# A gated DeltaNet and short-convolution trunk: two rings of two PSUM banks, projection units in two halves, and a new order of all engines

## What was changed

`take` no longer hands out four banks in one turn. Projection and gate units take banks 0 and 1 in turn, and all other pooled products (`css`, `row`, `kk`, `e`, `g`, `tr`, `ks`, `yt`) take banks 2 and 5 in turn. The two halves of a unit (four matmuls each, over half of the contraction) were called one behind the other; now other calls of TensorE stand between them in most places. The lists of calls of TensorE, ScalarE, VectorE and GpSimd are written anew: each has the same calls per pass, in another order and with the pass cut at another place, so that some calls move from `w0` to `w1`, `w1` to `w2` or `w2` to `w3`. `x0` gets one more wait, since it can now stand ahead of the last level of the solve before. `out_weights` is called one pass later, and the gate weights of the last group are still asked for at the head of pass 10, where GpSimd waits for the 32nd gate unit, which TensorE now computes in that same pass. The functions called are otherwise the same.

```diff
@@ -174,12 +174,14 @@
 
 
         GB = {}
-        turns = [0]
+        turns = {"units": 0, "short": 0}
+        BANKS = {"units": (0, 1), "short": (2, 5)}
 
         def take(e, key):
-            x = turns[0]
-            turns[0] += 1
-            b, pos = POOLED[x % len(POOLED)], x // len(POOLED)
+            pool = "units" if key[0] in ("c", "z") else "short"
+            x = turns[pool]
+            turns[pool] += 1
+            b, pos = BANKS[pool][x % 2], x // 2
             GB[key] = (b, pos)
             if pos:
                 e.wait_ge(S(f"gf{b}"), pos)
...
@@ -318,6 +320,8 @@
                 m.then_inc(S("tr_mm"), 1)
 
             def x0(n):
+                if n > 0:
+                    e.wait_ge(S("x_up"), 6 * n)
                 e.wait_ge(S("ueven"), n + 1)
                 e.wait_ge(S("u0"), n + 1)
                 for i in range(8):
...
                 w0, w1, w2, w3 = s, s - 1, s - 2, s - 3
+                if 0 <= w2 < NW:
+                    x_lv(2 * w2, 3)
+                if 0 <= w3 < NW:
+                    ytr(2 * w3, 1)
+                if 0 <= w2 < NW:
+                    q_lv(2 * w2, 3)
+                if 0 <= w3 < NW:
+                    z_half(2 * w3 + 1, 1, 0)
+                if 0 <= w2 < NW:
+                    gg(2 * w2, 1)
+                if 0 <= w3 < NW:
+                    s_prod(2 * w3 + 1, 1)
+                if 0 <= w2 < NW:
+                    kk(2 * w2 + 1, 1)
+                if 0 <= w3 < NW:
+                    o_prod(2 * w3 + 1, 1)
+                if 0 <= w2 < NW:
+                    m_lv(2 * w2, 4)
+                    ktr(2 * w2, 0)
+                if 0 <= w3 < NW:
+                    z_half(2 * w3 + 1, 1, 1)
+                if 1 <= w1 < NW:
+                    c_half(8 * w1 + 4, 0)
+                if 0 <= w2 < NW:
+                    x_lv(2 * w2, 4)
+                    q_lv(2 * w2, 4)
+                if 1 <= w1 < NW:
+                    c_half(8 * w1 + 4, 1)
+                    css_one(w1, 0)
+                if 0 <= w2 < NW:
+                    m_lv(2 * w2, 5)
+                if 1 <= w1 < NW:
+                    css_one(w1, 1)
+                if 0 <= w2 < NW:
+                    z_half(2 * w2, 0, 0)
+                    x_lv(2 * w2, 5)
+                    q_lv(2 * w2, 5)
+                    z_half(2 * w2, 0, 1)
+                    x0(2 * w2 + 1)
+                    m_lv(2 * w2, 6)
+                if 1 <= w1 < NW:
+                    css_one(w1, 2)
+                if 0 <= w2 < NW:
+                    ks(2 * w2, 0)
...
                     x_lv(2 * w2 + 1, 4)
                     q_lv(2 * w2 + 1, 4)
-                if 0 <= w1 < NW:
-                    ee(2 * w1, 1, 0)
-                if 0 <= w2 < NW:
-                    ytr(2 * w2, 0)
-                    o_prod(2 * w2, 1)
+                    gg(2 * w2 + 1, 1)
+                    z_half(2 * w2, 1, 1)
                     m_lv(2 * w2 + 1, 5)
-                if 0 <= w1 < NW:
-                    ee(2 * w1, 1, 1)
+                    ks(2 * w2 + 1, 0)
+                if 0 <= w1 < NW:
                     kk(2 * w1, 1)
                 if 0 <= w2 < NW:
-                    ktr(2 * w2 + 1, 1)
+                    z_half(2 * w2 + 1, 0, 0)
                     x_lv(2 * w2 + 1, 5)
                     q_lv(2 * w2 + 1, 5)
-                    z_half(2 * w2 + 1, 0, 0)
                     z_half(2 * w2 + 1, 0, 1)
+                if 1 <= w0 < NW:
+                    c_half(8 * w0, 0)
+                if 0 <= w2 < NW:
                     m_lv(2 * w2 + 1, 6)
-                    ks(2 * w2 + 1, 0)
-                if 1 <= w0 < NW:
-                    c_half(8 * w0, 0)
+                if 0 <= w1 < NW:
+                    ee(2 * w1 + 1, 0, 0)
+                if 1 <= w0 < NW:
                     c_half(8 * w0, 1)
                 if 0 <= w2 < NW:
                     q_lv(2 * w2 + 1, 6)
                 if 0 <= w1 < NW:
-                    ee(2 * w1 + 1, 0, 0)
                     x0(2 * w1)
                     ee(2 * w1 + 1, 0, 1)
+                if 1 <= w0 < NW:
+                    c_half(8 * w0 + 1, 0)
+                if 0 <= w1 < NW:
+                    m_lv(2 * w1, 1)
+                if 0 <= w2 < NW:
+                    ktr(2 * w2 + 1, 1)
+                if 1 <= w0 < NW:
+                    c_half(8 * w0 + 1, 1)
+                if 0 <= w2 < NW:
+                    ytr(2 * w2, 0)
+                if 0 <= w1 < NW:
+                    q_lv(2 * w1, 1)
                 if 0 <= w2 < NW:
...
-                if 0 <= w1 < NW:
-                    kk(2 * w1 + 1, 1)
-                    q_lv(2 * w1, 4)
-                    x_lv(2 * w1, 4)
-                if 1 <= w0 < NW:
-                    c_half(8 * w0 + 4, 0)
-                    c_half(8 * w0 + 4, 1)
-                if 0 <= w1 < NW:
-                    m_lv(2 * w1, 5)
-                    z_half(2 * w1, 0, 0)
-                    z_half(2 * w1, 0, 1)
-                    x_lv(2 * w1, 5)
-                    q_lv(2 * w1, 5)
-                if 0 <= w2 < NW:
-                    ytr(2 * w2 + 1, 0)
-                if 0 <= w1 < NW:
-                    z_half(2 * w1, 1, 0)
-                    z_half(2 * w1, 1, 1)
-                    m_lv(2 * w1, 6)
-                    x0(2 * w1 + 1)
-                    ktr(2 * w1, 1)
...
             for s in range(NW + 3):
                 w0, w1, w2, w3 = s, s - 1, s - 2, s - 3
+                if 0 <= w2 < NW:
+                    eexp(2 * w2 + 1, 1, 0)
+                if 1 <= w1 < NW:
+                    tap3(8 * w1 + 3)
+                if 0 <= w3 < NW:
+                    vcopy(2 * w3 + 1, 1)
+                if 0 <= w2 < NW:
+                    eexp(2 * w2 + 1, 1, 1)
+                if 0 <= w3 < NW:
+                    ycopy(2 * w3, 1)
+                if 0 <= w2 < NW:
+                    x_up(2 * w2, 3)
+                    gexp(2 * w2, 1)
+                if 1 <= w1 < NW:
+                    silu(8 * w1 + 1)
+                    silu(8 * w1 + 2)
+                if 0 <= w3 < NW:
+                    osquare(2 * w3 + 1, 1)
+                if 0 <= w2 < NW:
+                    x_up(2 * w2, 4)
+                if 0 <= w3 < NW:
+                    zsilu(2 * w3 + 1, 1)
+                if 1 <= w1 < NW:
+                    tap3(8 * w1 + 4)
+                if 0 <= w3 < NW:
+                    scopy(2 * w3 + 1, 1)
+                if 1 <= w1 < NW:
+                    silu(8 * w1 + 3)
+                if 0 <= w2 < NW:
...
             for s in range(NW + 3):
                 w0, w1, w2, w3 = s, s - 1, s - 2, s - 3
                 if 0 <= w2 < NW:
-                    masked(2 * w2 + 1, 3)
+                    masked(2 * w2, 3)
+                if 1 <= w1 < NW:
+                    tap(8 * w1 + 2, 0)
+                    tap(8 * w1 + 3, 2)
+                if 0 <= w3 < NW:
+                    yy(2 * w3 + 1, 0)
+                if 0 <= w2 < NW:
+                    u_up(2 * w2, 3)
+                if 1 <= w1 < NW:
+                    tap(8 * w1 + 3, 1)
+                    tap(8 * w1 + 3, 0)
+                if 0 <= w2 < NW:
+                    masked(2 * w2, 4)
+                    prod(2 * w2 + 1, 1, 0)
+                    prod(2 * w2 + 1, 1, 1)
+                    u_up(2 * w2, 4)
+                if 0 <= w3 < NW:
+                    state(2 * w3 + 1, 1)
+                if 0 <= w2 < NW:
+                    masked(2 * w2, 5)
...
             for s in range(NW + 3):
                 w0, w1, w2, w3 = s, s - 1, s - 2, s - 3
                 loads(s)
+                if 0 <= w2 < NW:
+                    resets(2 * w2 + 1)
+                if 0 <= w3 < NW:
+                    decay(2 * w3 + 1, 1)
+                if 1 <= w1 < NW:
+                    carried(8 * w1 + 2)
+                    refill(8 * w1 + 2)
+                if 0 <= w2 < NW:
+                    qdec(2 * w2, 1)
+                if 1 <= w1 < NW:
+                    carried(8 * w1 + 3)
+                    refill(8 * w1 + 3)
+                    square(w1, 1)
+                if 0 <= w2 < NW:
+                    u_zero(2 * w2 + 1)
+                if 1 <= w1 < NW:
+                    square(w1, 2)
+                    square(w1, 3)
+                if 0 <= w2 < NW:
+                    xreset(2 * w2 + 1)
+                if 0 <= w3 < NW:
+                    rscale(2 * w3 + 1, 1)
+                    if w3 == 13:
+                        out_weights()
+                if 0 <= w2 < NW:
+                    kscale(2 * w2, 0)
+                    decay(2 * w2, 0)
+                if 0 <= w1 < NW:
+                    columns(w1)
+                if 1 <= w1 < NW:
+                    carried(8 * w1 + 4)
+                    refill(8 * w1 + 4)
+                if 0 <= w2 < NW:
...
-                if 0 <= w2 < NW:
-                    rscale(2 * w2 + 1, 1)
-                    if w2 == 13:
-                        out_weights()
                 if 0 <= w1 < NW:
                     qdec(2 * w1, 0)
```

(192 more changed lines are left out.)

321 lines of the change are left out of this document (69 added, 252 removed).

## The computation

```python
def gated_deltanet_mixer(h, w_in, conv_w, a_log, dt_bias, norm_w, w_out):
    proj = h @ w_in
    qkv, z, b_logit, a_logit = jnp.split(proj, [...], axis=-1)
    qkv = jax.nn.silu(causal_depthwise_conv(qkv, conv_w))         # width 4
    q, k, v = jnp.split(qkv, [GDN_QK, 2 * GDN_QK], axis=-1)       # 8 k heads, 16 v heads, all of 128
    q, k = l2_normalize(q), l2_normalize(k)                       # each repeated for two v heads
    beta = jax.nn.sigmoid(b_logit)
    g = -jnp.exp(a_log) * jax.nn.softplus(a_logit + dt_bias)
    o = chunked_gated_delta_rule(q, k, v, g, beta)
    o = rms_norm(o, norm_w) * jax.nn.silu(z)
    return o.reshape(bsz, t, GDN_V) @ w_out

def chunked_gated_delta_rule(q, k, v, g, beta):
    ...
    u = lax.linalg.triangular_solve(ia, vb, ...)
    w = lax.linalg.triangular_solve(ia, kb * jnp.exp(g)[..., None], ...)
    ...
    def step(s, xs):
        q_c, k_c, u_c, w_c, qk_c, sd_c = xs
        v_new = u_c - jnp.einsum('bhck,bhkv->bhcv', w_c, s)
        o_c = jnp.einsum('bhck,bhkv->bhcv', q_c, s) + jnp.einsum('bhij,bhjv->bhiv', qk_c, v_new)
        s = s * sd_c[..., None, None] + jnp.einsum('bhck,bhcv->bhkv', k_c, v_new)
        return s, o_c

def short_conv_mixer(h, w_in, conv_w, w_out):
    u, b_gate, c_gate, z = jnp.split(h @ w_in, 4, axis=-1)
    y = b_gate * causal_depthwise_conv(c_gate * u, conv_w)        # width 3
    return (y * jax.nn.silu(z)) @ w_out

def reference(x, ...):                                            # x: (8, 2048, 1024) float32
    for i in range(2):                                            # layer 0: delta rule, layer 1: short conv
        h = rms_norm(x, pre_norm_w[i])
        y = mixer(h, ...)
        x = x + rms_norm(y, post_norm_w[i])
    return x
```

## Baseline

| what | us |
|---|---|
| median of 3 runs | 1710.53 |
| lowest and highest | 1708.63, 1710.6 |
| the profiled execution's own time | 1711.89 |
| its span on the slowest core | 1710.1 |
| spans of the eight cores | 1693.4 to 1710.1 |
| busy on that core: TensorE | 1510.4 |
| busy: VectorE | 1048.6 |
| busy: ScalarE | 1004.7 |
| busy: GpSimd | 950.5 |

### One profiled run, no edit

The page is one execution under the profiler, slowest core; times in us unless marked ns, Lnnn a source line. Parts: engine busy times, 40 slices in busy tenths (PEclk is TensorE's granted clock), DMA queues, the critical chain, the costliest instruction groups (busy, mean ns, idle before and its releaser), DMA issues.

```text
span 1710.1 us, 43162 instructions; the slowest of 8 cores (1693.4 to 1710.1 us)
## 1 busy us (share of the span) xinstructions
PE 1510.4 (88%) x13198; PEld 851.8 (50%) x13372; DVE 1048.6 (61%) x1657; ACT 1004.7 (59%) x2352; POOL 950.5 (56%) x1697
## 2 busy tenths in 40 slices
PE   1658899889999898899997779999999999999997
PEld 1335565556656555565555534444444444444443
DVE  1647888888888888798887525553334443344221
ACT  3657899899999899899998724341111111111211
POOL 5657777787777877687777522223433333333233
PEclk9879999999999999999998878889999999999998
DMA  9233100100000102100006154344442221211242
GB/s 203 85 50 51 20 10 3 27 2 3 2 3 2 27 3 33 21 2 3 2 3 84 19 127 124 111 125 95 79 70 40 35 50 25 50 25 26 86 151 108
DMA packets 33533, 84.74 MB, mean 50 GB/s; under 512 B 3872, under 2 KB 4128, under 8 KB 33312
## 3 DMA queue, kind: packets, MB, share of 16 engines
q0 software_dynamic: 20496, 37.82, 14.1%
q1 hardware_dynamic: 12816, 44.15, 7.9%
HBM read 103.00 MB, written 16.78 MB: 70 GB/s over the span
## 4 chain that ended last, share of the span: by engine, by line
PE 54%; ACT 16%; issue 12%; POOL 7%; DVE 6%; DMA 2%; POOLq 1%; ACTq 1%; SPq 0%; DVEq 0%
PE psum L219 53%; ACT L654 3%; ACT ex L654 3%; DVE cacc L996 3%; ACT X L654 2%; ACT oj L654 2%; PE psum L220 2%; DMA AQ<-x 1%; DMA wn<-pre_norm_w 1%; ACT cacc L654 1%; ACT bv L654 1%; POOL qd L1456 1%; ACT vn L654 1%; ACT yT L654 1%; POOL rk L1390 1%
## 5 line engine op out<-in xcount | busy, mean ns | idle before, releaser
L996 DVE SCALAR_TENSOR_TENSOR cacc<-psum,gcw,cacc 128x512 f32<-128x512 f32 x384 | 283.9, 746 | 36.7 <-ACT cacc L654 25.9
L219 PE MATMUL psum<-yT,scwa 128*128 128x512 bf16 x1003 | 225.3, 384 | 2.9 <-ACT yT L963 1.8
L219 PE MATMUL psum<-yT,gw 128*128 128x512 bf16 x1004 | 221.3, 379 | 1.1
L654 ACT ACTIVATE scrB<-psum 128x512 f32<-128x512 f32 x64 | 38.2, 597 | 290.6 <-PE psum L219 290.6
L219 PE MATMUL psum<-hT,yT 128*128 128x512 bf16 x724 | 189.0, 405 | 8.0 <-ACT ex L654 3.0
L996 DVE SCALAR_TENSOR_TENSOR U<-psum,E_l,U 128x512 bf16<-128x512 f32 x192 | 143.2, 746 | 36.2 <-PE psum L219 34.9
L219 PEld LDWEIGHTS psum<-yT,scwa 128*128 128x128 bf16 x1024 | 101.0, 99 | 125.2 <-issue 15.1
L997 DVE TENSOR_TENSOR sc_cu<-psum,scrA 128x512 f32<-128x512 f32 x64 | 44.3, 692 | 191.3 <-PE psum L219 188.3
L219 PEld LDWEIGHTS psum<-yT,gw 128*128 128x128 bf16 x1024 | 100.3, 98 | 120.7
L997 DVE TENSOR_TENSOR Mb<-psum,mask 128x512 bf16<-128x512 f32 x192 | 131.8, 687 | 34.8 <-PE psum L219 34.1
L996 DVE SCALAR_TENSOR_TENSOR sc_t<-sc_cu,sc_cw,sc_t 128x512 f32<-128x512 f32 x128 | 96.2, 751 | 72.6 <-POOL sc_t L1659 66.0
(11 more groups left out here) (167 smaller groups left out, 3544.7 us busy)
## 6 DMA issues: line engine op xcount, KB each, us to landing
xs<-x SPq DMA_DIRECT2D x16, 512.0 KB, 4.5
scwa<-w_sc POOLq DMA_DIRECT2D x32, 256.0 KB, 6.7
mid<-xs SPq DMA_DIRECT2D x16, 512.0 KB, 5.3
xs<-mid SPq DMA_DIRECT2D x16, 512.0 KB, 3.3
gw<-w_sc POOLq DMA_DIRECT2D x32, 256.0 KB, 6.9
out<-xs SPq DMA_DIRECT2D x16, 512.0 KB, 2.7
AQ<-x SPq DMA_DIRECT2D x8, 512.0 KB, 6.5
yT<-x SPq DMA_DIRECT2D x8, 512.0 KB, 8.0
```

What stands on the lines that cost most here:

```text
L219: mm = lambda out, l, r, start=True, stop=True: e.matmul(out, lhsT=l, rhs=r, start=start, stop=stop)
L654: act = lambda out, i, f, **kw: e.activation(out=out, in_=i, func=f, **kw)
L996: stt = lambda o, a, s, b, op0, op1: e.scalar_tensor_tensor(out=o, in0=a, scalar=s, in1=b, op0=op0, op1=op1)
```

## A guess before measuring

The prediction took ScalarE's 50.2 us per pass as the floor, with slack between in-order queues above it. It summed 1710.5 - 21 + 3 = 1692.5 us and predicted 1693 us, range 1672 to 1725 us.

## On the chip

The kernel now needs 2.7% more time.

| | before | after |
|---|---|---|
| median | 1709.58 us | 1755.52 us |
| lowest | 1699.34 us | 1755.14 us |
| spans of the eight cores, profiled | 1693.4 to 1710.1 us | 1746.2 to 1754.1 us |

The change made the kernel slower: the ratio is 1.0273, with a 95% interval of 1.0246 to 1.0300. One execution of the changed kernel, with a low clock on a whole die, is left out of the ratio (without it the median is 1755.16 us), and so are such executions in all times and ratios of the experiments.

The account below looks back on a forecast made before the run.

Parts of the forecast that it names:

- What bounds the stretch: Pipelined loop, sixteen passes: three engines nearly full, ScalarE's 50.2 us the floor of a 52.9 us pass, the rest queue slack.
- the six table loads per pass: ScalarE in each pass: three switches from Exp to Silu and back in either order, so 7.7 us stay.
- The sum: Sixteen passes: at most 2.7 us each can go, about half expected, 1.3 us each, 21 us; 3 us added elsewhere.
- Halves lie better between the steps of the solve than whole units: TensorE's queue: a 1.5 us half fits the gap of a 0.69 or 0.75 us VectorE step better than a 3.0 us unit.
- Short products no longer queue behind a unit's bank: TensorE's banks in the loop: short products stop waiting for a unit's bank, which three taps hold; no size of its own.
- The strongest way to the other side: Two banks for thirty short products per pass: products wait, each pass grows 1 us, 1728 us; slower given 0.28.
- One-off costs: Prologue with two banks instead of four for eight units, some 2 us; GpSimd's gate wait in pass ten, about 1 us.

## Review

### Why the prediction was wrong

The prediction was 1693 us with a range up to 1725 us; the kernel took 1755.5 us instead of 1709.6.

The main cause of the loss is the order of the calls, which puts waits between engines at fixed places in the pipelined loop; at one more place it is the ring of two banks for the short products (all products of TensorE into the pooled banks but the projection and gate units). Sixteen passes of the same work each pay them: fifteen passes grew from 812.1 to 850.2 us, mean of the cores, while ScalarE's busy time per mean pass stayed at 50 us and VectorE's at 46. The largest single place found is one small product of TensorE, the decay rows (`gg`) of a window's first 128 tokens. With this one call moved ahead by three calls, and rings and halves left alone, fifteen passes took 15.3 us less. Each alone, one short product taken off the bank that is held longest gave 8.7 us, and weight loads of GpSimd moved to where they hold nothing up gave 6.8, and 5.3 more ahead of the passes. With all three together fifteen passes took 822.6 us, so that 27.6 of the 38.1 us were back with the rest of the change in place. The other 10.5 us are open.

Point by point:

- What bounds the stretch. The prediction said that ScalarE, TensorE and VectorE are all nearly full, that ScalarE's 50.2 us per pass is the floor, and that a pass above it consists of slack that in-order queues leave. No run speaks against this, and the six table loads per pass stayed at 7.7 us. But the pass that it was read from, 52.9 us, was a good one: the mean over fifteen was 54.1 us.
- The sum. The prediction took the distance to that floor as something to win, and half of it, 1.3 us per pass, as won. This is the step that failed. No row showed that the new order fits together better; an order of four engines can only be priced by following, for each call, which engine has its input ready when. Read so, the diff shows the failing place: ScalarE's read of the decay rows (`gexp`) stands behind a Silu and so needs a table load, the product that it reads stands on TensorE behind half a unit, and the next but one short product (`ee`) takes the same bank. ScalarE stood 0.98 us, the table took 1.28 us, TensorE stood 1.09 us. Instead of -1.3 us the term measured +2.5 us per pass (38.1 over fifteen).
- A table load behind a wait. At this place ScalarE's load began at 709.71 us, after 0.98 us of waiting for the product, so the switch was added to the wait and not hidden in it. The Trainium skill, page "ScalarE: Activation LUTs", section "What ACT_TABLE_LOAD costs", gives 1283 ns for the load, and the trace has a mean of 1283 ns before and after. It adds a drain for 2.66 us in all; here the Exp that followed began 1.30 us after the load had begun (709.71 to 711.01 us), and where ScalarE did not wait, a load in the same pass began at 731.76 us, 0.02 us after the operation before it had ended. So the measured switch is hardly more than the load, and the measurement decides.
- Halves lie better between the steps of the solve than whole units. In the new order this is right: with the units joined again fifteen passes needed 70.1 us more, 920.3 us. It was taken as a gain over the old order, though, whose calls were placed around whole units, and there it was not tried. The sizes were misread too: eight matmuls of 380 ns overlap, so a unit takes 1.89 us and not 3.0, and a half 1.03 us and not 1.5 (the row of eight in the last fence of this section; four took 1.03 us, from 709.74 us on). The gap that a half was to fill was smaller than thought.
- Short products no longer queue behind a unit's bank. This was right: TensorE's waits for a unit's last tap fell from 8.0 us in 560 to 0.2. But the two banks that remained for thirty short products cost more than that: the sums of squares hold one of them until ScalarE has read them, behind another table load, and the transposes that come two takes later waited 1.3 us a pass. With that product alone on another bank 8.7 us came back in fifteen passes.
- The strongest way to the other side was given as waits for banks that add 1 us per pass, 1728 us (16 us on the base of 1710.5 are 1726.5, and 1729.5 with the 3 us paid once). TensorE's waits for banks grew by just that, from 1.5 to 2.7 us per pass, and at two places stand for nearly all of the new level (12.8 + 11.2 us in ten passes). The passes grew by 2.5 us, so the rival was the right kind and too small. One of the two waits went away when the order changed at one call, for 15.3 us, the other when one product got another bank, for 8.7 us.
- One-off costs were put at 3 us. They were 12.2 us at the entry and about 5 in pass 10. GpSimd now issued eight loads in 4.4 us ahead of the first columns, since the pass was cut elsewhere; with the columns ahead of the loads the entry came 5.3 us sooner. In the prologue two banks had to do for the first eight units, and TensorE waited four times for VectorE's last tap to free one, where the kernel before has no such wait; the table of waits of the changed kernel from 35 to 95 us, and one of the four:

```profile
PE psum L221 <- DVE cacc L1016: 7.4, 4, 1.9
...
74.43 1.89 PE L221 MATMUL psum<-hT,yT 128*128 128x512 bf16 x8 [1.88 <-DVE cacc L1016]
```

  These 7.4 us, against 2 predicted, are about what the experiment did not give back of the entry (6.9 us). That they are the cause is argued; four banks in the prologue alone were not tried.
- What the 10.5 us of fifteen passes are that no experiment gave back is not shown. GpSimd, busy 39.2 us of a pass of 52.9 before, was left out as having slack. After, it waits up to 7.6 us for VectorE ahead of `u_zero` and then runs squares, scalings and columns nearly back to back, from 704 to 739 us of one pass, and the sums of squares on TensorE wait for it once a pass, 6.9 us in ten passes with the three placements in. No less a candidate is TensorE's wait for the solve's `X` from ScalarE, its longest in total after the change: 3.0 us before, 15.3 after, and 11.9 with the three placements. Neither was tested.
- The clock. TensorE's granted clock, 1.00 before in the passes shown, was 0.97 after: stretches of 3.4 us at 1.2 GHz, 8.4 per core against 3.8 before, 50 of 67 of them right behind the wait for the bank of the sums of squares. Cores of the changed kernel with ten and with five such stretches differ by 5.3 us in fifteen passes (852.6 and 847.3), so the clock makes 3 to 5 of the 38.1 us, an estimate. It is a consequence of the stalls: with one product on another bank the stretches fell to 2.8 per core, and 29.4 of the 38.1 us remained. Unread matmuls put into the wait for the squares, which precedes only 9 of the 67, took 1.68 us a pass, and fifteen passes took 6.4 us more.

### What to carry to other kernels

Where several engines are each nine tenths busy in one loop, a new order of calls has no price in the rows of the old one: busy time says only how much could be won, and each call has to be followed to the engine that needs its result. Waits that come exactly once per pass in the table of waits are places in the lists, and moving one call can be worth a third of the loss. Set the whole table of before beside that of after: an order that adds such waits may also have removed others. When a ring of buffers gets shorter, look first at the product that holds one longest, and when a loop is cut at another place, look at what now stands behind loads or waits that come only in some passes.

### What the runs showed that was not expected

- The low clock was cheap here: 3.4 us at 1.2 GHz cost about 1 us (852.6 against 847.3 us for fifteen passes with ten and five of them). Before filling a stall to keep the clock up, look which stall the low stretches follow: the filled one preceded 9 of 67, and the kernel took 1766.4 us instead of 1755.5.
- Idle time at one wait is no measure of what its removal gives: 12.8 us in ten passes fell to 2.4, the next wait in the queue grew from 6.4 to 14.3 us, and still 8.7 us in fifteen passes came back, some 5 of them, by the estimate above, through the 5.6 low stretches of the clock that went with it.
- Whole units cost 4.7 us a pass in an order laid out for halves, more than the 2.5 us a pass that the change lost: the parts of a schedule can't be priced one by one against the old kernel.
